# An input projection in three fp32r products, with head scales and bias tables moved

**Trace summary.** One profiled execution on the slowest core, in us unless ns is written; L12 is line 12 of the kernel. 1 busy time (PEld: TensorE's weight loads), 2 busy tenths in 40 slices (PEclk: granted clock), 3 DMA queues, 4 the chain that ended last, 5 costly groups with the idle time before them and its releaser, 6 DMA issues.

```text
span 1944.9 us, 25246 instructions
## 1 busy us (share of the span) xinstructions
PE 1853.0 (95%) x8978; PEld 1409.2 (72%) x8978; DVE 1236.5 (64%) x1314; ACT 982.3 (51%) x1072; POOL 299.8 (15%) x592
## 2 busy tenths in 40 slices
PE   5999999899999989778999999999999999999996
PEld 2445454788888876554888888888888888888885
DVE  2121742423333332573898988989989899898996
ACT  2002322432222121363577777777777777777773
POOL 6887701002020224101000000000000000000000
PEclk8999999999999999998899999999999999999998
DMA  9254990323222233402599998999989999998993
GB/s 373 118 218 139 339 397 0 119 76 115 81 109 86 82 128 131 128 37 87 192 362 352 357 372 346 360 351 358 370 346 363 349 358 370 347 361 348 364 366 150
DMA packets 72087, 481.69 MB, mean 248 GB/s; under 512 B 8336, under 2 KB 11536, under 8 KB 17168
## 3 DMA queue, kind: packets, MB, share of 16 engines
q1 hardware_dynamic: 68432, 470.82, 63.5%
q0 software_dynamic: 2448, 7.61, 1.5%
q10 hardware_dynamic: 1136, 2.33, 0.4%
HBM read 473.41 MB, written 7.32 MB: 247 GB/s over the span
## 4 chain that ended last, share of the span: by engine, by line
PE 93%; DVE 3%; issue 2%; ACT 1%; DMA 1%; SPq 0%; POOL 0%; DVEq 0%; ACTq 0%
PE bank L966 32%; PE bank L980 16%; PE bank L712 12%; PE bank L565 6%; PE bank L682 4%; PE bank L741 3%; PE bank L729 3%; PE bank L779 3%; PE bank L519 2%; PE bank L939 2%; PE bank L949 1%; PE bank L650 1%; DMA ring<-in_ev_mod 1%; PE bank L633 1%; PE bank L544 1%
## 5 line engine op out<-in xcount | busy, mean ns | idle before, releaser
L1672 DVE TENSOR_TENSOR rest<-ring,WR 128x2048 fp32r<-128x2048 f32 x336 | 758.3, 2287 | 79.3 <-ACT WR L1265 78.9
L1265 ACT ACTIVATE WR<-ring 128x2048 fp32r<-128x2048 f32 x336 | 632.0, 1916 | 50.7 <-DMA ring<-in_experts 49.7
L966 PE MATMUL bank<-WR,xer 128*128 128x512 f32 x1792 | 580.2, 395 | 0.7 <-DVE s5v L1813 0.7
L966 PEld LDWEIGHTS bank<-WR,xer 128*128 128x128 f32 x1792 | 337.3, 188 | 68.6 <-issue 0.8
L966 PE MATMUL bank<-rest,xer 128*128 128x512 f32 x896 | 350.2, 391 | 0.0
L980 PE MATMUL bank<-WR,heTr 128*128 128x512 f32 x896 | 281.9, 392 | 0.0
L712 PE MATMUL bank<-hTr,WR 128*128 128x512 f32 x672 | 207.3, 390 | 0.0
L980 PEld LDWEIGHTS bank<-WR,heTr 128*128 128x128 f32 x896 | 168.3, 188 | 34.3
L966 PEld LDWEIGHTS bank<-rest,xer 128*128 128x128 f32 x896 | 168.9, 189 | 32.5
L980 PE MATMUL bank<-rest,heTr 128*128 128x512 f32 x448 | 174.5, 389 | 0.0
L1539 DVE TENSOR_TENSOR rest<-ring,WR 128x2048 fp32r<-128x2048 f32 (+2 forms) x38 | 79.7, 2099 | 124.9 <-ACT WR L1198 124.8
(11 more groups left out here) (315 smaller groups left out, 2034.0 us busy)
## 6 DMA issues: line engine op xcount, KB each, us to landing
ring<-in_experts SPq DMA_DIRECT2D x336, 1024.0 KB, 4.8
ring<-in_ev_mod SPq DMA_DIRECT2D x24, 1024.0 KB, 10.5
ring<-in_od_mod SPq DMA_DIRECT2D x24, 1024.0 KB, 11.5
ring<-in_ffn_up SPq DMA_DIRECT2D x22, 1024.0 KB, 6.9
ring<-in_ffn_down SPq DMA_DIRECT2D x12, 768.0 KB, 5.2
ring<-in_ev_in SPq DMA_DIRECT2D x8, 1024.0 KB, 10.1
ring<-in_ev_out SPq DMA_DIRECT2D x4, 1024.0 KB, 10.9
ring<-in_od_out SPq DMA_DIRECT2D x4, 1024.0 KB, 14.2
```

The lines of the kernel that those rows point to most:

```text
L966: mm = pe.matmul(bank[m % 2][:, :], xer[:, i, 4 * kh + k, :], w[j][:, 512 * k:512 * k + 512], start=(kh == 0 and k == 0 and x == 0), stop= ...
L1265: act.activation(part(0, h), ring[:, h % HALVES, :], ACT.Copy).then_inc(split_hi, 1)
L1672: dve.tensor_tensor(part(1, h), ring[:, h % HALVES, :], part(0, h).bitcast(F32), ALU.subtract).then_inc(split_lo, 1)
```

**Old kernel.**

| what | before |
| --- | --- |
| median of three runs | 1953.74 us (1951.21 to 1955.06) |
| profiled execution, own time | 1946.65 us |
| its span | 1944.9 us |
| mean granted clock of TensorE | 0.981 of full speed |
| PE / DVE / ACT / POOL busy | 1853.0 / 1236.5 / 982.3 / 299.8 us |
| chain that ended last | PE 93%, DVE 3%, issue 2%, ACT 1%, DMA 1% |

**Computes.**

```python
def even_layer(x, xc, ...):
    h  = modulate(rms_norm(x,  norm_mix), sh1,  sc1)  @ w_in     # w_in: 1024 x 2048
    hc = modulate(rms_norm(xc, norm_mix), csh1, csc1) @ w_in
    u, q, k, v = jnp.split(h, cuts, axis=-1)                     # four strips of 512
    q = rms_norm(split_heads(q, 8, 64), q_gain)
    k = rms_norm(split_heads(k, 8, 64), k_gain)
    ...
    o_lat = concat([fourier_mix(u), neighbourhood_attention(q, k, v, kc, vc, rpb)])
    x = x + g1 * (o_lat @ w_out)
    ...
```

**Patch.** Both factors of the projection are split into a part rounded to fp32r and the remainder, and each product becomes three: rounded by rounded, rounded by remainder, remainder by rounded. The half strips are split into `WR` and `rest`; the chunks of `hT` into `h0r`, in space free at that time, and `h0l`, in place. The first strip runs chunk by chunk, with the four tiles in four banks; the other three tile by tile. The head gains are columns now, and are multiplied in as q and k are copied after the turn. On GpSimd the gains are gone, the biases of heads 0 and 1 follow table 7, those of heads 2 and 3 follow table 11, and heads 4 to 7 alternate with tables 12 to 15. The bodies of `table`, `load_bias` and `head_bias` are those of before. One buffer of the tables moves from `S` into `tail`.

```diff
+        with nc.sbuf_tensor("mixr", [P, 6656 + 4096 + FC * TOK], F32R) as mixr:
+            pass
+        h0r = [WR[:, 3, TOK * c:TOK * (c + 1)] if c < 4 else mixr[:, 1024 + TOK * (c - 4):1024 + TOK * (c - 3)]
+               if c < 6 else mixr[:, 3072 + TOK * (c - 6):3072 + TOK * (c - 5)] for c in range(DC)]
+        h0l = [mixr[:, 6656 + TOK * c:6656 + TOK * (c + 1)] for c in range(DC)]
-        prod = [S[:, 0:1152], B[:, 9216:10368]]
+        prod = [tail[:, 2224:3376], B[:, 9216:10368]]
+        def in_half(x):
+            h = 2 * S_IN_E[x // 2] + x % 2
+            return h, ring[:, h % HALVES, :], WR[:, x % 3, :], rest[:, h % HALVES, :]
 # TensorE, w_in_even
-                for j in range(16):
-                    n, t = divmod(j, 4)
-                    if t == 0:
-                        wait_slot(pe, S_IN_E[n])
...
+                for c in range(DC):
+                    if c % 4 == 0:
+                        pe.wait_ge(win_lo, c // 4 + 1)
+                    pe.wait_ge(h0_lo, c + 1)
+                    w = [v.rearrange("p (k n) -> p k n", k=4)[:, c % 4, :] for v in in_half(c // 4)[2:4]]
+                    for t in range(TILES):
+                        h = [v[c][:, t * P:(t + 1) * P] for v in (h0r, h0l)]
+                        for y, (i, k) in enumerate(PASSES):
+                            mm = pe.matmul(bank[4 + t][:, :], h[i], w[k], start=(c == 0 and y == 0),
+                                           stop=(c == DC - 1 and y == 2))
+                        if c == DC - 1:
+                            mm.then_inc(in_psum, 1)
+                    if c == 3:
+                        mm.then_inc(win_used, 1)
+                modulation(4, (0, 1))
+                for j in range(4, 16):
                     n, t = divmod(j, 4)
+                    pe.wait_ge(*((in_copied, j - 3) if j < 8 else (in_normed, j - 7)))
                     for c in range(DC):
-                        mm = pe.matmul(bank[4 + j % 4][:, :], hT[:, c, t * P:(t + 1) * P], w[:, c, :],
-                                       start=(c == 0), stop=(c == DC - 1))
+                        x = 2 * n + c // 4
+                        if t == 0 and c % 4 == 0:
+                            pe.wait_ge(win_lo, x + 1)
+                        w = [v.rearrange("p (k n) -> p k n", k=4)[:, c % 4, :] for v in in_half(x)[2:4]]
+                        h = [v[c][:, t * P:(t + 1) * P] for v in (h0r, h0l)]
+                        for y, (i, k) in enumerate(PASSES):
+                            mm = pe.matmul(bank[4 + j % 4][:, :], h[i], w[k], start=(c == 0 and y == 0),
+                                           stop=(c == DC - 1 and y == 2))
+                        if t == 3 and c % 4 == 3 and c < DC - 1:
+                            mm.then_inc(win_used, 1)
 # TensorE, qk_turn_even
-                        pe.wait_ge(head_ready, 4 * (n + 1))
+                        pe.wait_ge(in_normed, 4 * (n + 1))
 # ScalarE
+            def split_in(x):
+                h, w, hi, _ = in_half(x)
+                act.wait_ge(half_landed[h % HALVES], 16 * (h // HALVES + 1))
+                if x >= 3:
+                    act.wait_ge(*((win_used, x // 2) if x % 2 else (in_psum, 4 * (x // 2 - 1))))
+                act.activation(hi, w, ACT.Copy).then_inc(win_hi, 1)
             act.wait_ge(coef_ready, 1)
             act.wait_ge(ht_act, 4)
+            split_in(0)
             for c in range(0, DC, 2):
...
                 ins.then_inc(h0_act, 1)
+                for cc in (c, c + 1):
+                    act.wait_ge(h0_act if cc == c else h0_dve, cc // 2 + 1)
+                    act.activation(h0r[cc], hT[:, cc, :], ACT.Copy).then_inc(h0_hi, 1)
+            for x in range(1, 4):
+                split_in(x)
             for j in range(16):
...
+                if t in (0, 2) and 1 <= n < 3:
+                    split_in(2 * n + 2 + t // 2)
             for j in range(0, 8, 2):
-                act.activation(hT[:, j, :], bank[0][:, :], ACT.Copy).then_inc(qk_act, 1)
+                act.activation(hT[:, j, :], bank[0][:, :], ACT.Copy,
+                               scale=vec[:, V_HCOL + j // 4:V_HCOL + j // 4 + 1]).then_inc(qk_act, 1)
 # VectorE
+            def split_in(x):
+                _, w, hi, lo = in_half(x)
+                dve.wait_ge(win_hi, x + 1)
+                dve.tensor_tensor(lo, w, hi.bitcast(F32), ALU.subtract).then_inc(win_lo, 1)
             for c in range(1, DC, 2):
...
                 ins.then_inc(h0_dve, 1)
+                if c == 1:
+                    split_in(0)
+                for cc in (c - 1, c):
+                    dve.wait_ge(h0_hi, cc + 1)
+                    dve.tensor_tensor(h0l[cc], hT[:, cc, :], h0r[cc].bitcast(F32), ALU.subtract).then_inc(h0_lo, 1)
+            for x in range(1, 4):
+                split_in(x)
...
+                if t in (0, 2) and 1 <= n < 3:
+                    split_in(2 * n + 2 + t // 2)
...
-                dve.tensor_copy(hT[:, j, :], bank[1][:, :]).then_inc(qk_dve, 1)
+                dve.tensor_scalar(hT[:, j, :], bank[1][:, :], vec[:, V_HCOL + j // 4:V_HCOL + j // 4 + 1], None,
+                                  ALU.mult).then_inc(qk_dve, 1)
 # GpSimd
-            for k in range(2 * PAIRS):
-                if k in (11, 14):
-                    gains((k - 11) // 3)
...
+            for k in range(8):
+                table(k)
+            load_bias(0)
+            for h in range(2):
+                head_bias(h)
+            for k in range(8, 12):
+                table(k)
+            head_bias(2)
+            head_bias(3)
+            for k in range(12, 16):
+                table(k)
+                head_bias(k - 8)
             for i in range(2):
                 pool.wait_ge(prod_saved[i], 16 * PAIRS)
-            load_bias(0)
-            for h in range(NA_HEADS):
...
```

More of the change, by code:

```diff
@@ L81 @@
 V_NORM, V_MODB, V_ARE, V_AIM, V_STEP, V_D, V_GLUB = 0, 32, 128, 144, 160, 176, 178
-V_HEAD, V_RB, V_RW, V_ALL = 180, 436, 444, 508
+V_HEAD, V_RB, V_RW, V_HCOL, V_ALL = 180, 436, 444, 508, 510
 H_EQ, H_EK, H_OQ, H_OK = range(4)
@@ L288, in build @@
             sem("cond_ready"), sem("mod_psum"), sem("mod_row"), sem("mod_turned"), sem("mod_ready"))
-        h0_act, h0_dve = sem("h0_act"), sem("h0_dve")
+        h0_act, h0_dve, h0_hi, h0_lo = sem("h0_act"), sem("h0_dve"), sem("h0_hi"), sem("h0_lo")
+        win_hi, win_lo, win_used = sem("win_hi"), sem("win_lo"), sem("win_used")
         coef_ready, square_sum, xn_ready, xn_turned, ht_act, ht_dve = (
@@ L551, in w_in_even @@
             def w_in_even():
-                for j in range(16):
-                    n, t = divmod(j, 4)
-                    if t == 0:
-                        wait_slot(pe, S_IN_E[n])
[L556 to L561, removed]
-                    for c in range(DC):
-                        if j == 0:
-                            pe.wait_ge(h0_act if c % 2 == 0 else h0_dve, c // 2 + 1)
-                        mm = pe.matmul(bank[4 + j % 4][:, :], hT[:, c, t * P:(t + 1) * P], w[:, c, :],
-                                       start=(c == 0), stop=(c == DC - 1))
+                for c in range(DC):
[12 more added lines that the diff above has]
+                        mm.then_inc(win_used, 1)
@@ L787, in turn_odd @@
                     if jj == 0:
-                        pe.wait_ge(head_ready, 12)
+                        pe.wait_ge(head_ready, 4)
                     if jj == 3:
-                        pe.wait_ge(head_ready, 16)
+                        pe.wait_ge(head_ready, 8)
                     pe.wait_ge(qk_act if j % 2 == 0 else qk_dve, j // 2)
@@ L1448, in _ @@
             dve.reciprocal(s5v[:, 1, :], s5v[:, 1, :]).then_inc(s5_rden, 1)
-            for hg in (H_EQ, H_OQ):
-                g = vec[:, V_HEAD + hg * HD:V_HEAD + (hg + 1) * HD]
+            for g in (vec[:, V_HCOL:V_HCOL + 1], vec[:, V_HEAD + H_OQ * HD:V_HEAD + (H_OQ + 1) * HD]):
                 step(dve.tensor_scalar(g, g, HD ** -0.5, None, ALU.mult))
@@ L1468, in _ @@
                 ins.then_inc(h0_dve, 1)
-            for j in range(4, 12):
+                if c == 1:
[5 more added lines that the diff above has]
+                split_in(x)
+            for j in range(16):
                 n, t = divmod(j, 4)
-                if t == 0:
+                if t == 0 and 1 <= n < 3:
                     modulation_row(3 + n)
[L1473 to L1481, removed]
+                if 1 <= n < 3:
+                    dve.wait_ge(in_squared, j - 3)
+                    dve.tensor_reduce(hss[:, 0:8], sq[:, j % 2, :].rearrange("p (h d) -> p h d", d=HD), AX,
+                                      ALU.add).then_inc(in_summed, 1)
+                    dve.wait_ge(in_summed, j - 3)
+                    rsqrt_mean(hss[:, 0:8], hss[:, 0:8], HD)
+                    dve.tensor_tensor(hn[:, n, t, :].rearrange("p (h d) -> p h d", d=HD),
+                                      bank[4 + j % 4][:, :].rearrange("p (h d) -> p h d", d=HD),
```

(34 more changed lines are left out.)

**After the run.** The kernel needs nearly the same time, 0.34% less.

| what | before | after |
| --- | --- | --- |
| median of six runs each | 1951.62 us (1946.88 to 1955.06) | 1944.41 us (1943.05 to 1946.79) |
| ratio to before, 95% interval | | 0.9966 (0.9951 to 0.9981) |
| profiled execution, own time / span | 1946.65 / 1944.9 us | 1943.05 / 1941.0 us |
| mean granted clock | 0.981 | 0.976 |

A forecast was written before the change was run, and what follows sets the result against it. TensorE, which never waits from 42.9 to 165.4 us, was taken to bound the kernel and carry everything later: 1953.7 − 24.0 + 3.9 + 1 = 1934.6 us. It predicted 1934.5 us, range 1929 to 1944.

The forecast's parts named there:

- three fp32r products save 24.0 us of TensorE: Even input projection: sixteen tiles take 87.4 us in three fp32r products instead of 111.4, so TensorE gains 24.0 us.
- the first split: Start of the even input projection: only the first pair is exposed; TensorE starts near 46.7 instead of 42.8, losing 3.9 us.
- The later splits: Even input projection: a four-tile chunk keeps TensorE 2.73 us, either other engine about 1.1; later halves have over 4.2 us slack.
- the rival, that no split overlaps: Even input projection: eight times 4.2 us, or 33.6, against 24.0 gained; kernel takes 1963 us; chance of slower 0.03.
- that tie: Even attention: head 7's bias ready near 213.6 us, just when attention asks for it; 1 us taken off, an estimate.
- let everything else move with TensorE: After the projection: everything later is carried by TensorE and moves with it; attention starts near 173 instead of 193.3 us.
- priced a table at 5.1 us: GpSimd: a bias waits behind a table of 5.1 us, so each head costs about 9 us after the Fourier mixing.
- 19 were forecast: Whole kernel: the gain of 19 us forecast, with 1934.5 us predicted.

**Why the prediction was wrong.**

**The projection: right in mechanism and nearly in size.** The forecast was that three fp32r products save 24.0 us of TensorE and that the first split (a rounded copy and a remainder of the first half strip), which nothing hides, gives back 3.9. In the traces two tiles fall from 13.93 to 11.15 us, and the delay from the modulation's coefficients to the first product grows from 1.27 to 5.09 us, by 3.8. From the coefficients to the turning of q and k it is 106.9 us after 125.5: 18.6 us saved where 20.1 were forecast. The later splits were hidden, as expected; the rival, that no split overlaps, did not come about.

**The attention: the step that failed.** The prediction asked only whether GpSimd delivers the position biases in time, found the last one just in time, put 1 us for that tie, and let everything else move with TensorE. What it did not ask is what GpSimd's tables do to VectorE while they run beside it. In the first profile the last bias was ready at 219.1 us instead of 213.6, but VectorE nowhere waited long for a bias, as the attention was late already. The normalisation of the scores took 4.21 and 3.59 us, where 0.49 is its time, while GpSimd's masked bias and products ran in an unbroken row. TensorE stood idle for 4.95 and 3.16 us before its next strip of modulation weights (work that it does between the heads), and the strip then ran mostly at the lower of its two clock levels, 1.2 GHz (a mean granted clock of 0.58): 3.26 and 3.24 us instead of 1.92. The kernel before had this once, with 2.83 us of waiting and a strip of 3.35 us. The attention took 101.0 us instead of 93.2: 7.8 us lost where 1 had been put.

The size of the tie failed as well. In a second profile of the same kernel, whose tokens were ready 4 us earlier, the attention took 95.6 us: one normalisation took 2.98 us, and VectorE waited 4.2 us for the last bias. There the chain of waits runs through GpSimd's work and transfers from 9 us until that bias had come, at 218.2 us: in that time GpSimd, and not TensorE, set the pace.

The main cause that the runs show is thus the place of GpSimd's four tables inside the attention, by the held normalisation and by late biases; no run takes away one of the two alone. Without the products of these tables the kernel took 1937.3 us. With all the work done, but the four tables behind the last bias and paused after each product, it took 1936.2 us, 0.9928 of the kernel before (0.9907 to 0.9948), with an attention of 94.0 us. The changed kernel itself took 1941.0 us beside these two and 1944.4 in the first comparison; its sixteen runs lie between 1936.0 and 1946.8. So the tables cost about 5 us, half of the 10 that were missing in that comparison (9.1 us gained where 19 were forecast). With the plain projection of before, and only the biases between the tables and the head scales changed, the attention took 100.1 us in the one execution that was profiled, which took 1960.4 us in all; by the medians the whole kernel, with 1953.5 us, lost only about 2. Pauses alone, in the order of the change, gave 1951.7 us: the normalisations fell to at most 1.69 us, but GpSimd became so slow that VectorE waited 9.8 us for biases in the attention.

**GpSimd's own slowing was left out.** The prediction priced a table at 5.1 us, as in the kernel before, and put nothing for what the change does to GpSimd ahead of the attention. Its eighth table ended at 141.0 us, where it had ended at 121.2: VectorE's splits, which the change adds, held GpSimd in turn, and a product of 0.62 us took 2.67 beside one. The held normalisation does not need this delay: with the plain projection, which has no splits, it took 4.21 us too. The late bias of the second profile does: two products of 2.63 us and one of 2.69 stand in its chain of waits on GpSimd ahead of the biases.

**What is not of the change.** In the first profile the coefficients were ready 3.7 us later than before, since turning the normed tokens ran at a mean granted clock of 0.53, from 29 to 41 us, where the kernel before had 0.78 from 29 to 37. The same kernel in another execution had 0.81, and its coefficients at 41.3 us, so this belongs to the execution. Behind the attention the first profile lost another 3.1 us, in small pieces over the odd layer. The changed kernel and all its variants, that with the plain projection too, are 3.0 to 6.9 us longer there than the one profile of the kernel before, which at 1946.7 us lies 5 below its median; the runs do not tell what part of the loss is chance. Even with the tables out of the way the kernel took 1936.2 us beside 1950.1 of the kernel before, 13.9 us less and not 19; the other half was not taken apart.

**What to carry to other kernels.**

When work moves on a helper engine, ask not only whether its results come in time, but what runs beside it and shares its way to memory: an instruction of half a microsecond on the critical path can wait for several instructions off it, up to 4.2 us here. Put such rows where the other engine has slack, and let the helper pause between instructions only where it is not itself asked for next. When a table of times is carried from the old trace to the new kernel, the helper's own slowing by the work that was added belongs in it.

**What the runs showed of the hardware.**

VectorE's normalisation (one input, within SBUF, 0.49 us) did not merely take turns with GpSimd: it waited through a masked bias and three or four products, up to 4.21 us, though not each time (0.57 and 0.84 us within another row), and with a pause after each of GpSimd's instructions it waited for one of them, 1.69 us at most. The Trainium skill, SBUF — State Buffer, "Who interferes with whom", says that VectorE and GpSimd share a pair of ports, that whichever starts first holds it for the whole instruction, and that `tensor_scalar` can take it when its operands meet certain conditions. The trace agrees that one of the two waits for the other, but shows a wait of several of GpSimd's instructions and not of one.

The other way round, a timeline of the changed kernel shows a product of GpSimd beside one of VectorE's splits, which reads two tensors in SBUF:

```profile
112.14 2.51 DVE L1508 TENSOR_TENSOR rest<-ring,WR 128x2048 fp32r<-128x2048 f32 x1 [2.81 <-ACT WR L1131]
112.47 2.67 POOL L2058 TENSOR_TENSOR B<-rows 128x256 f32<-128x256 f32 x1
...
115.09 0.62 POOL L2059 TENSOR_TENSOR B<-rows 128x256 f32<-128x256 f32 x1
```

The same section of the Trainium skill says that a VectorE instruction with two inputs in SBUF contends with GpSimd's reads; the trace agrees, with 2.67 us for a product that takes 0.62 alone.
